# Decoder layer on eight cores: the query and key of each decay level share one 104-row tile, the whole-range decays ride along in one product, and the constants come in three pieces

## The chip, the cores and the metric

The kernel runs on all 8 cores of one Trainium2 chip. Each core works by itself; nothing is exchanged on the chip. The metric is the device time in microseconds of the slowest core, the median of several executions. Lower is better.

## The reference

One step of one hybrid decoder layer in float32. Two groups of heads work side by side: HGRN2 (8 heads, state 128x128) and a sliding-window attention (16 query heads, 4 key/value heads of 64, window 128, T5 bias, learned sinks). Then an output projection and a SwiGLU feed-forward layer (2048 to 5632 to 2048). The inputs are a prompt of 256 tokens and 8 sample sequences of 4 tokens. The part that the change touches is the HGRN2 scan:

```python
b = jnp.cumsum(lfc, axis=2)                       # running sum of log decays
o_inter = jnp.einsum('bhtk,bhkv->bhtv', qc * jnp.exp(b), state)
diff = b[:, :, :, None, :] - b[:, :, None, :, :]
decay = jnp.where(causal, jnp.exp(jnp.where(causal, diff, 0.0)), 0.0)
a = jnp.einsum('bhtk,bhtsk,bhsk->bhts', qc, decay, kc)
o_intra = jnp.einsum('bhts,bhsv->bhtv', a, vc)
new_state = (jnp.exp(b_last[:, :, 0, :])[..., None] * state
             + jnp.einsum('bhsk,bhsv->bhkv', kc * jnp.exp(b_last - b), vc))
```

## The kernel before

**Tiling.** A core owns 40 tokens (`OWN`): 32 of the prompt and 8 of two sample sequences. It also forms the keys and values of the tokens ahead of them, so its projections run over token tiles of 128.

**The stream of weights.** All weights come as 196 slabs of 128x2048 floats (1 MB each), in the order in which they are used. For slab `i`, SyncE (SP) issues the load into one of six `raw` buffers, ScalarE (ACT) rounds it into `wh` (`high(i)`, L463), VectorE (DVE) makes the remainder `wl = raw - wh` (`low(i)`, L742), and TensorE (PE) multiplies with both. PE runs the slab either with the full token tiles (24 matmuls, L1101 and L1105; slabs 0 to 11 and 36 to 43) or with the own tokens alone (8 matmuls of 512 columns, L1113 and L1116). High and low part of the own tokens lie in one stationary tile of 104 columns (`STAT`): 0 to 39 and 64 to 103.

**The order.** Each engine has a written-out program: a loop over the slabs, and ahead of slab `i` the small work of `at(i)` (ACT, DVE, POOL) or `before(i)` (PE). Engines meet by semaphores alone. An engine works strictly in order, so an instruction that waits holds everything behind it.

**The small work around the change.** At `before(21)` PE sums the log decays of the own tokens from the start of their sequence (`start_sums`, L1174); ACT takes the exponent into `w_b` at `at(24)`. At `before(27)`, behind the attention scores, `whole_decays` (L1212) multiplies `w_b` with three unit columns of `const`, which picks the last token of each of the three sequences: the decay over the whole range, turned. ACT copies it into `dec` (L576).

The decays between two tokens are factored over five levels (1, 2, 4, 8, 16 tokens) for each half of the heads, which makes ten units `u`. A unit is: a sum on PE (`level_sums`, L1184, 40x512), its exponent on ACT (L616), two products on DVE (`q_lv` L936, `k_lv` L937), eight transposes on PE (`level_turned`, L1273), one copy on ACT (`lv_t`, L622), four matmuls on PE (`level_products`, L1282), mask and sum on DVE (L947, L954). Unit `u` is spread over steps 32+u to 38+u. PSUM banks 4 and 5 take turns for the sums and the products, banks 6 and 7 for the transposes. At `before(37)` the decayed query is turned (`own_q_turned`, L1289).

**The constants.** `const` (128x1538) holds identity, triangular masks, the 0/1 matrices of the sums, masks, and the bias and sink selectors. SP loads it behind slab 3 and ahead of the four loads of the inputs in natural order (512 KB each) and slab 4. POOL copies the 0/1 matrices into `sums01`. `bias_by_distance` (L1153 to L1155, `before(5)`) reads the selectors.

## Time and profile before

| | us |
|---|---|
| median of three runs | 732.54 (732.13 to 735.19) |
| the profiled execution | 731.86 |
| its span, slowest core (core 4) | 730.0 |
| its span, fastest core (core 1) | 723.1 |
| busy in core 4: PE, PEld, DVE, ACT | 570.8, 371.4, 567.4, 470.4 |

The span runs from the first to the last instruction of a core; the profiled execution's time is 1.86 us longer than its longest span. PE is the matmul stream, PEld the loads of stationary tiles, which overlap it. All times below are counted from the start of the span. A busy share of the whole span says little here, as the kernel has stages with different limits.

### The profile page before, as it was taken

How to read it: one execution, taken by the hardware profiler on the slowest of the kernel's cores; microseconds unless marked ns; L12 is line 12 of the kernel's file. 1: busy time of each engine (PE TensorE's matmuls, PEld its weight loads, DVE VectorE, ACT ScalarE, POOL GpSimd, SP SyncE). 2: the span in 40 equal slices, each digit the busy share in tenths (PEclk: the TensorE clock that was granted, in tenths of full speed). 3: DMA queues.
4: the chain of work that ended last, by engine and by line, in shares of the span. 5: the costliest groups of instructions: out<-in, count | busy, mean ns of one | idle time of the engine just before them, and what ended most of it. 6: DMA issues, size and time to landing. Idle time of an engine off the chain costs nothing.

```text
span 730.0 us, 6618 instructions; the slowest of 8 cores (723.1 to 730.0 us)
## 1 busy us (share of the span) xinstructions
PE 570.8 (78%) x2411; PEld 371.4 (51%) x2411; DVE 567.4 (78%) x448; ACT 470.4 (64%) x407; POOL 17.9 (2%) x32
## 2 busy tenths in 40 slices
PE   4959986898999996886978776677777758666775
PEld 3737654565677764543655443344434435343433
DVE  3625897968577776898998978888888878777777
ACT  4357785859355367688765656777666766666664
POOL 1201000000000010000000000000000000000000
PEclk9979998779799999799998989999999989999999
DMA  8998878888453698999999999999999999999993
GB/s 212 295 332 269 264 249 298 273 260 285 132 173 116 178 290 251 284 317 343 343 331 323 325 328 331 345 348 341 331 331 344 344 349 335 325 350 345 342 331 119
DMA packets 34360, 213.23 MB, mean 292 GB/s; under 512 B 5741, under 2 KB 6445, under 8 KB 9832
## 3 DMA queue, kind: packets, MB, share of 16 engines
q1 hardware_dynamic: 32744, 207.59, 86.3%
q0 software_dynamic: 1584, 5.23, 2.8%
q8 instruction: 19, 0.31, 0.2%
q14 instruction: 13, 0.11, 0.1%
HBM read 210.79 MB, written 2.90 MB: 293 GB/s over the span
## 4 chain that ended last, share of the span: by engine, by line
DMA 37%; PE 26%; DVE 20%; ACT 8%; issue 6%; SPq 2%; DVEq 0%; ACTq 0%
DMA raw<-in_weights 37%; DVE wl L742 15%; PE bank L1101 7%; ACT wh L463 7%; PE bank L1105 3%; PE bank L1116 3%; PE bank L1113 2%; PE bank L1139 1%; PE bank L1127 1%; PE bank L1164 1%; PE bank L1136 1%; DVE reg_s L1008 1%; PE bank L1273 1%; PE bank L1124 1%; SPq L320 1%
## 5 line engine op out<-in xcount | busy, mean ns | idle before, releaser
L742 DVE TENSOR_TENSOR wl<-raw,wh 128x2048 fp32r<-128x2048 f32 x192 | 438.0, 2288 | 115.4 <-ACT wh L463 90.4
L463 ACT ACTIVATE wh<-raw 128x2048 fp32r<-128x2048 f32 x191 | 362.9, 1910 | 155.4 <-DMA raw<-in_weights 134.2
L1116 PE MATMUL bank<-wl,own_s 128*104 128x512 f32 x448 | 138.6, 434 | 77.2 <-DVE wl L742 77.0
L1116 PEld LDWEIGHTS bank<-wl,own_s 128*104 128x104 f32 x448 | 74.3, 181 | 136.6 <-DVE wl L742 116.3
L1113 PE MATMUL bank<-wh,own_s 128*104 128x512 f32 x448 | 135.6, 428 | 8.1 <-ACT wh L463 8.0
L1101 PE MATMUL bank<-wh,reg_x 128*128 128x512 f32 (+1 forms) x320 | 85.1, 422 | 20.9 <-ACT wh L456 9.3
L1113 PEld LDWEIGHTS bank<-wh,own_s 128*104 128x104 f32 x448 | 77.9, 181 | 42.7 <-ACT wh L463 8.9
L1101 PEld LDWEIGHTS bank<-wh,reg_x 128*128 128x128 f32 (+1 forms) x320 | 61.4, 196 | 39.3 <-ACT wh L456 9.3
L1127 PE MATMUL bank<-wl,reg_x 128*104 128x512 f32 x144 | 42.6, 419 | 27.4 <-DVE wl L742 27.4
L1127 PEld LDWEIGHTS bank<-wl,reg_x 128*104 128x104 f32 x144 | 22.4, 172 | 46.9 <-DVE wl L742 41.3
L1124 PE MATMUL bank<-wh,reg_x 128*104 128x512 f32 x144 | 41.4, 411 | 5.5 <-DVE ga L760 5.4
L1105 PE MATMUL bank<-wl,reg_x 128*128 128x512 f32 (+1 forms) x160 | 39.7, 390 | 0.0
L1124 PEld LDWEIGHTS bank<-wh,reg_x 128*104 128x104 f32 x144 | 24.2, 174 | 17.4 <-DVE ga L760 5.8
L1105 PEld LDWEIGHTS bank<-wl,reg_x 128*128 128x128 f32 (+1 forms) x160 | 28.9, 181 | 7.6
L476 ACT ACTIVATE parts<-bank 40x512 f32<-40x512 f32 x28 | 16.5, 589 | 9.1 <-PE bank L1116 8.8
L622 ACT ACTIVATE lv_t<-bank 128x320 f32<-128x320 f32 x10 | 4.3, 433 | 26.1 <-PE bank L1273 26.1
L936 DVE TENSOR_TENSOR reg_h<-qa,qb 40x512 f32<-40x512 f32 x10 | 6.8, 681 | 10.9 <-PE bank L1273 9.6
L1139 PE MATMUL bank<-wl,reg_x 128*104 128x512 f32 x32 | 9.4, 415 | 7.0 <-DVE wl L742 7.0
L1136 PE MATMUL bank<-wh,own_s 128*104 128x512 f32 x32 | 11.3, 486 | 3.6 <-DVE own_s L992 3.6
L1139 PE MATMUL bank<-wl,own_s 128*104 128x512 f32 x32 | 10.6, 461 | 2.4 <-DVE wl L742 2.4
L760 DVE TENSOR_TENSOR ga<-bank,parts 40x512 f32<-40x512 f32 x13 | 8.8, 677 | 3.9 <-issue 3.9
L616 ACT ACTIVATE qb<-bank 40x512 f32<-40x512 f32 x10 | 5.9, 587 | 7.8 <-PE bank L1184 7.7
(280 smaller groups left out, 437.4 us busy)
## 6 DMA issues: line engine op xcount, KB each, us to landing
raw<-in_weights SPq DMA_DIRECT2D x191, 1024.0 KB, 13.9
reg_h<-in_x_a SPq DMA_DIRECT2D x4, 256.0 KB, 9.3
raw<-in_weights SPq DMA_DIRECT2D x4, 256.0 KB, 7.5
reg_h<-in_x_b SPq DMA_DIRECT2D x4, 256.0 KB, 9.8
reg_s<-in_state_in POOLq DMA_DIRECT2D x2, 512.0 KB, 8.1
sample_state<-reg_s POOLq DMA_DIRECT2D x2, 512.0 KB, 10.7
const<-in_c_all SPq DMA_DIRECT2D x1, 769.0 KB, 19.2
qa<-in_n_a SPq DMA_DIRECT2D x1, 512.0 KB, 21.0
```

Source lines behind the costliest of these rows:

```text
L463: nc.scalar.activation(wh[:, i % WH, :], raw[:, i % RAW, :], ACT.Copy).then_inc(high_done, 1)
L476: nc.scalar.activation(parts[0:OWN, n % 2, :], bank[b][LOW:STAT, :], ACT.Copy).then_inc(s["lo_done"], 1)
L742: tt(wl[:, i % WL, :], raw[:, i % RAW, :], wh[:, i % WH, :].bitcast(F32), ALU.subtract).then_inc(low_done, 1)
L760: ins = tt(to, bank[b][0:OWN, :], parts[0:OWN, n % 2, :], ALU.add)
L1101: mm(out[t], x[t][:, 4 * q + k, rows[t]], hi[:, k, :], start=(q == 0 and k == 0 and x is xh), stop=False)
L1105: ins = mm(out[t], xh[t][:, 4 * q + k, rows[t]], lo[:, k, :], start=False, stop=(q == 3 and k == 3))
L1113: mm(bank[b][0:STAT, :], own_s[:, slot[4 * q + k], :], hi[:, k, :], start=(q == 0 and k == 0), stop=False)
L1116: ins = mm(bank[b][0:STAT, :], own_s[:, slot[4 * q + k], :], lo[:, k, :], start=False, stop=(q == 3 and k == 3))
L1124: mm(bank[n][0:STAT, :], stat, hi[:, n, :], start=first, stop=False)
L1127: ins = mm(bank[n][0:STAT, :], stat, lo[:, n, :], start=False, stop=False)
L1136: mm(bank[n][0:STAT, :], stat[:, 4 * half + k, :], hi[:, k, :], start=False, stop=False)
L1139: ins = mm(bank[n][0:STAT, :], stat[:, 4 * half + k, :], lo[:, k, :], start=False, stop=(half == 1 and k == 3))
```

## The change

Four edits, made together:

1. **Stacked units.** ACT copies the key into rows 64 to 103 of the query's tile `qa` (at step 21). The 0/1 matrix of each level is doubled, so that one level sum gives 104 rows with the same 40 sums at rows 0 and 64. One exponent, one product (`p_lv`), four transposes of 104 rows and one copy of 416 columns follow per unit. The four matmuls of `level_products` stay as they are.
2. **Banks and steps.** The sums use bank 4 alone and the products bank 5 alone. The sum of unit `u` moves from step 32+u to 33+u, the mask from 38+u to 37+u.
3. **Whole decays.** `start_sums` has three more columns, so that the exponent gives 43 rows, the last three being the whole-range decays; they are turned together with the query (`own_q_turned`, 43 columns a head) and copied into `dec` at step 39. `whole_decays` and its copy are gone.
4. **Constants.** `const` shrinks to 128x843. The selectors (`first`, 128x452) and the 0/1 matrices (`sums_f`, 128x584) are loaded from POOL's queue at the start, into free columns of `parts`. `line` moves into `parts` too, so DVE waits at step 19 until it has been sent.

```diff
-    sums = np.zeros((OWN, 1 + len(LEVELS), OWN))
-    sums[:, 0] = same_o & (so <= to)
+    sums = np.zeros((OWN, N_SUMS), np.float32)
+    sums[:, 0:OWN] = same_o & (so <= to)
+    sums[:, OWN:OWN + 1 + SB] = seq[:OWN][:, None] == np.arange(1 + SB)[None, :]
...
-        sums[:, 1 + n] = same_o & (up | down)
+        for at0 in (LOW + PAIR * n, 2 * LOW + PAIR * n):
+            sums[:, at0:at0 + OWN] = same_o & (up | down)
...
-        w_lv, q_lv, k_lv = (t.rearrange("p (n c) -> p n c", n=2) for t in (qb[:, :], lf[0], reg_s[:, 1, :]))
+        w_lv, p_lv = (t.rearrange("p (n c) -> p n c", n=2) for t in (qb[:, :], lf[0]))
+        sums_f = parts[:, 0:2, :].rearrange("p n c -> p (n c)")[:, 3 * P:3 * P + N_SUMS]
+        line = parts[0:BH, 3, 0:LINE]
+        first = parts[:, 2, 0:N_FIRST]
...
-            pool.wait_ge(s["const_in"], 16)
+            pool.dma_start(first, c_first).then_inc(s["first_c"], 16)
+            pool.dma_start(sums_f, c_sums).then_inc(s["sums_in"], 16)
+
+            pool.wait_ge(s["first_c"], 16)
             pool.wait_ge(s["sink_in"], 16)
-            nc.gpsimd.tensor_copy(sums01[:, :], const[:, C_SUMS:C_SUMS + N_SUMS]).then_inc(s["sums_set"], 1)
-            mul(sink[:, 1:1 + KVH], const[0:BH, C_KMASK:C_KMASK + KVH], sink[:, 0:1].broadcast_to([BH, KVH]), ALU.mult)\
+            pool.wait_ge(s["sums_in"], 16)
+            nc.gpsimd.tensor_copy(sums01[:, :], sums_f).then_inc(s["sums_set"], 1)
+            mul(sink[:, 1:1 + KVH], first[0:BH, C_KMASK:C_KMASK + KVH], sink[:, 0:1].broadcast_to([BH, KVH]), ALU.mult)\
                 .then_inc(s["sink_spread"], 1)
...
-                        ins = nc.scalar.activation(w_b[0:OWN, BLK * n:BLK * n + BLK], bank[6 + n][0:OWN, :], ACT.Exp)
+                        ins = nc.scalar.activation(w_b[0:OWN + 1 + SB, BLK * n:BLK * n + BLK],
+                                                   bank[6 + n][0:OWN + 1 + SB, :], ACT.Exp)
                     ins.then_inc(s["wb_done"], 1)
+                if i == 21:
+                    act.wait_ge(s["lf_done"], 2)
+                    nc.scalar.activation(qa[LOW:STAT, :], ka[0][0:OWN, :], ACT.Copy).then_inc(s["k_stacked"], 1)
...
-                if i == 30:
-                    act.wait_ge(s["dec_done"], 1)
-                    nc.scalar.activation(dec[:, :, :], bank[1][:, 0:AH * (1 + SB)]
-                                         .rearrange("p (h n) -> p h n", h=AH), ACT.Copy).then_inc(s["dec_copied"], 1)
...
-                        act.wait_ge(s["qw_done"], u - 1)
-                        act.wait_ge(s["kw_done"], u - 1)
-                    nc.scalar.activation(w_lv[0:OWN, u % 2, :], bank[4 + u % 2][0:OWN, :], ACT.Exp).then_inc(s["e_exp"], 1)
+                        act.wait_ge(s["pw_done"], u - 1)
+                    nc.scalar.activation(w_lv[0:PAIR, u % 2, :], bank[4][0:PAIR, :], ACT.Exp).then_inc(s["e_exp"], 1)
...
-                    nc.scalar.activation(lv_t[:, u % 2, :], bank[6 + u % 2][:, 0:8 * OWN], ACT.Copy).then_inc(s["lvt_a"], 1)
+                    nc.scalar.activation(lv_t[:, u % 2, :], bank[6 + u % 2][:, 0:4 * PAIR], ACT.Copy).then_inc(s["lvt_a"], 1)
...
-                    nc.scalar.activation(qt_t[:, :, :], turned, ACT.Copy).then_inc(s["qt_copied2"], 1)
+                    nc.scalar.activation(dec[:, :, :], turned[:, :, OWN:OWN + 1 + SB], ACT.Copy)
+                    nc.scalar.activation(qt_t[:, :, :], turned[:, :, 0:OWN], ACT.Copy).then_inc(s["qt_copied2"], 1)
...
+                    dve.wait_ge(s["line_out"], 16)
...
-                    cols = slice(BLK * half, BLK * half + BLK)
-                    tt(q_lv[0:OWN, u % 2, :], qa[0:OWN, cols], w_lv[0:OWN, u % 2, :], ALU.mult).then_inc(s["qw_done"], 1)
-                    tt(k_lv[0:OWN, u % 2, :], ka[0][0:OWN, cols], w_lv[0:OWN, u % 2, :], ALU.mult).then_inc(s["kw_done"], 1)
-                if 0 <= i - 38 < UNITS:
-
-                    u = i - 38
+                    dve.wait_ge(s["k_stacked"], 1)
+                    tt(p_lv[0:PAIR, u % 2, :], qa[0:PAIR, BLK * half:BLK * half + BLK], w_lv[0:PAIR, u % 2, :], ALU.mult)\
+                        .then_inc(s["pw_done"], 1)
+                if 0 <= i - 37 < UNITS:
...
-                if u >= 2:
-                    pe.wait_ge(s["e_exp"], u - 1)
+                if u:
+                    pe.wait_ge(s["e_exp"], u)
                 else:
                     pe.wait_ge(s["sum_done"], 4)
-                mm(bank[4 + u % 2][0:OWN, :], sums01[:, OWN * (1 + lv):OWN * (2 + lv)], own_lf[:, BLK * half:BLK * half + BLK],
+                mm(bank[4][0:PAIR, :], sums01[:, LOW + PAIR * lv:LOW + PAIR * (lv + 1)], own_lf[:, BLK * half:BLK * half + BLK],
...
-            def whole_decays():
-
-                pe.wait_ge(s["wb_done"], 1)
-                pe.wait_ge(s["kt_copied"], 1)
-                for h in range(AH):
-                    ins = mm(bank[1][:, (1 + SB) * h:(1 + SB) * (h + 1)], w_b[0:OWN, P * h:P * h + P],
-                             const[0:OWN, C_LAST:C_LAST + 1 + SB], start=True, stop=True)
-                ins.then_inc(s["dec_done"], 1)
...
-                pe.wait_ge(s["qw_done"], u + 1)
-                pe.wait_ge(s["kw_done"], u + 1)
-                for n, a in enumerate((q_lv, k_lv)):
-                    for h in range(4):
-                        at0 = OWN * (4 * n + h)
-                        ins = turn(bank[6 + u % 2][:, at0:at0 + OWN], a[0:OWN, u % 2, P * h:P * h + P], id_own)
+                pe.wait_ge(s["pw_done"], u + 1)
+                for h in range(4):
+                    ins = turn(bank[6 + u % 2][:, PAIR * h:PAIR * h + PAIR], p_lv[0:PAIR, u % 2, P * h:P * h + P],
+                               ident[0:PAIR, 0:PAIR])
...
-                if u >= 2:
-                    pe.wait_ge(s["s_masked"], u - 1)
+                if u:
+                    pe.wait_ge(s["s_masked"], u)
                 for h in range(4):
-                    q, k = lv_t[:, u % 2, OWN * h:OWN * h + OWN], lv_t[:, u % 2, OWN * (4 + h):OWN * (4 + h) + OWN]
-                    ins = mm(bank[4 + u % 2][LOW:STAT, OWN * h:OWN * h + OWN], k, q, start=True, stop=True)
+                    q, k = (lv_t[:, u % 2, PAIR * h + at0:PAIR * h + at0 + OWN] for at0 in (0, LOW))
+                    ins = mm(bank[5][LOW:STAT, OWN * h:OWN * h + OWN], k, q, start=True, stop=True)
...
-                    ins = turn(bank[0][:, OWN * h:OWN * h + OWN], w_b[0:OWN, P * h:P * h + P], id_own)
+                    ins = turn(bank[0][:, (OWN + 1 + SB) * h:(OWN + 1 + SB) * (h + 1)], w_b[0:OWN + 1 + SB, P * h:P * h + P],
+                               ident[0:OWN + 1 + SB, 0:OWN + 1 + SB])
...
-                if 0 <= i - 32 < UNITS:
-                    level_sums(i - 32)
+                if 0 <= i - 33 < UNITS:
+                    level_sums(i - 33)
```

What this does to the order on PE, at three places. First, steps 26 to 28: the last scores of the attention, then slabs 27 and 28. L1224 and L1225 (in the kernel after: L1223 and L1224) are the scores, L1113 and L1116 (after: L1121 and L1124) the slabs. Before:

```order
L1225 MATMUL bank<-reg_s,ga 32x264
L1224 MATMUL bank<-reg_s,ga 128x168
L1225 MATMUL bank<-reg_s,ga 32x264
L1212 MATMUL bank<-const,reg_h 128x3 x8
L1113 MATMUL bank<-wh,own_s 104x512 x4
L1116 MATMUL bank<-wl,own_s 104x512 x4
L1113 MATMUL bank<-wh,own_s 104x512 x4
```

After:

```order
L1224 MATMUL bank<-reg_s,ga 32x264
L1223 MATMUL bank<-reg_s,ga 128x168
L1224 MATMUL bank<-reg_s,ga 32x264
L1121 MATMUL bank<-wh,own_s 104x512 x4
L1124 MATMUL bank<-wl,own_s 104x512 x4
L1121 MATMUL bank<-wh,own_s 104x512 x4
```

The eight matmuls of `whole_decays` between the scores and slab 27 are gone.

Second, steps 32 to 34, from the end of the turned probabilities (L1237; after: L1236) to the start of the attention values (L1255; after: L1254), and below them the end of the values and slab 34. Before, the sums of units 0 and 1 (L1184) stand ahead of slabs 32 and 33, and that of unit 2 behind the values:

```order
L1237 MATMUL bank<-const,reg_h 40x128
L1184 MATMUL bank<-own_lf,sums 40x512
L1113 MATMUL bank<-wh,own_s 104x512 x4
L1116 MATMUL bank<-wl,own_s 104x512 x4
L1184 MATMUL bank<-own_lf,sums 40x512
L1113 MATMUL bank<-wh,own_s 104x512 x4
L1116 MATMUL bank<-wl,own_s 104x512 x4
L1255 MATMUL bank<-reg_h,kv_a 64x2x32
...
L1260 MATMUL bank<-ga,kv_a 64x2x8
L1184 MATMUL bank<-own_lf,sums 40x512
L1113 MATMUL bank<-wh,own_s 104x512 x4
L1116 MATMUL bank<-wl,own_s 104x512 x4
```

After, where the sums are L1192:

```order
L1236 MATMUL bank<-const,reg_h 40x128
L1121 MATMUL bank<-wh,own_s 104x512 x4
L1124 MATMUL bank<-wl,own_s 104x512 x4
L1192 MATMUL bank<-own_lf,sums 104x512
L1121 MATMUL bank<-wh,own_s 104x512 x4
L1124 MATMUL bank<-wl,own_s 104x512 x4
L1254 MATMUL bank<-reg_h,kv_a 64x2x32
...
L1259 MATMUL bank<-ga,kv_a 64x2x8
L1192 MATMUL bank<-own_lf,sums 104x512
L1121 MATMUL bank<-wh,own_s 104x512 x4
L1124 MATMUL bank<-wl,own_s 104x512 x4
```

Unit 0's sum now stands where unit 1's stood, and unit 1's sum behind the attention values.

Third, one unit's share of a step in the stage of the values (step 37): sum, transposes, products, and the turned query. Before:

```order
L1105 MATMUL bank<-wl,reg_x 128x512 x8
L1184 MATMUL bank<-own_lf,sums 40x512
L1273 MATMUL bank<-const,reg_h 128x40 x4
L1273 MATMUL bank<-const,reg_s 128x40 x4
L1282 MATMUL bank<-lv_t 40x40 x4
L1289 MATMUL bank<-const,reg_h 128x40 x8
L1101 MATMUL bank<-wh,reg_x 128x512 x16
L1105 MATMUL bank<-wl,reg_x 128x512 x8
```

After:

```order
L1113 MATMUL bank<-wl,reg_x 128x512 x8
L1192 MATMUL bank<-own_lf,sums 104x512
L1269 MATMUL bank<-const,reg_h 128x104 x4
L1279 MATMUL bank<-lv_t 40x40 x4
L1286 MATMUL bank<-const,reg_h 128x43 x8
L1109 MATMUL bank<-wh,reg_x 128x512 x16
L1113 MATMUL bank<-wl,reg_x 128x512 x8
```

Eight transposes of 40 columns became four of 104, the sum gives 104 rows in place of 40, and the turned query has 43 columns a head.

## Rows read from the trace of the kernel before

**Rows 1.** Stretches of core 4: busy us (instructions) of each engine, clock, DMA share, GB/s

```profile
20.00:40.00 20.00, 16.27 (x71) 12.82 (x69) 10.95 (x11) 6.11 (x6) 4.50 (x7) 1.00 1.00 289
...
220.00:240.00 20.00, 20.00 (x120) 15.75 (x120) 15.01 (x20) 12.13 (x13) 0.00 (x0) 1.00 0.46 136
...
600.00:700.00 100.00, 72.43 (x279) 42.81 (x277) 76.75 (x35) 63.75 (x35) 0.00 (x0) 1.00 1.00 341
```

**Rows 2.** Cores: span, mean granted clock of TensorE

```profile
core 1: 723.1 us, clock 0.955
...
core 4: 730.0 us, clock 0.939
```

**Rows 3.** Timeline of PE, core 1: start us, us; the whole decays, the HGRN2 output

```profile
150.61 3.57 PE L1212 MATMUL bank<-const,reg_h 40*128 40x3 f32 x16
...
266.23 0.41 PE L1314 MATMUL bank<-reg_h,kv_b 40*40 40x128 f32 x2
```

**Rows 4.** Timeline of PE, core 4: the HGRN2 output

```profile
269.37 0.41 PE L1314 MATMUL bank<-reg_h,kv_b 40*40 40x128 f32 x2
```

**Rows 5.** Chain that ended last (core 4), up to 60 us: start us, us, what

```profile
14.69 28.54 DMA raw<-in_weights
```

**Rows 6.** The chain in the stage of the values, one unit

```profile
212.57 1.81 PE bank L1105 x8
214.38 0.23 PE bank L1184
214.62 0.62 PE bank L1273 x8
215.24 0.43 PE bank L1282 x8
```

**Rows 7.** The chain around the whole decays

```profile
154.98 2.29 PE bank L1212 x16
...
160.98 0.02 ACT parts L476
```

**Rows 8.** Timeline of DVE there: the last instruction of the softmax shift

```profile
157.82 0.16 DVE L808 TENSOR_TENSOR ast<-sinks,ast 128x5 f32<-128x5 f32 x1
```

**Rows 9.** Timeline of PE: transposes of 128 columns at full clock, one between them

```profile
172.26 0.27 PE L1232 MATMUL bank<-const,reg_h 128*128 128x128 f32 x1
...
172.48 0.27 PE L1232 MATMUL bank<-const,reg_h 128*128 128x128 f32 x1
```

**Rows 10.** Timeline of ACT and DVE in a unit; in brackets idle before, releaser

```profile
207.71 0.44 ACT L622 ACTIVATE lv_t<-bank 128x320 f32<-128x320 f32 x1 [3.81 <-PE bank L1273]
207.81 0.68 DVE L936 TENSOR_TENSOR reg_h<-qa,qb 40x512 f32<-40x512 f32 x1 [1.61 <-PE bank L1273]
...
209.83 0.32 DVE L954 TENSOR_TENSOR kv_b<-kv_b,kv_a 40x160 f32<-40x160 f32 x1
```

**Rows 11.** ACT, a copy of 1024 columns: busy us, mean ns

```profile
L537 ACT ACTIVATE own_lf<-reg_h 64x1024 fp32r<-64x1024 f32 x1 | 1.0, 1037 | 0.0
```

**Rows 12.** Timeline of ACT: the root of step 24 and its wait

```profile
135.72 0.21 ACT L555 ACTIVATE qrs<-qrs 40x8 f32<-40x8 f32 x1 [1.00 <-DVE qrs L765]
```

**Rows 13.** Timeline behind the attention values, steps 34 and 35

```profile
190.51 0.59 ACT L616 ACTIVATE qb<-bank 40x512 f32<-40x512 f32 x1 [7.73 <-PE bank L1184]
190.70 2.29 DVE L742 TENSOR_TENSOR wl<-raw,wh 128x2048 fp32r<-128x2048 f32 x1
...
195.71 1.09 PE L1116 MATMUL bank<-wl,own_s 128*104 128x512 f32 x4
...
197.18 1.89 ACT L463 ACTIVATE wh<-raw 128x2048 fp32r<-128x2048 f32 x1
```

**Rows 14.** Stretches of core 4 around the scores and the decays

```profile
150.00:154.00 4.00, 4.00 (x17) 1.73 (x16) 3.83 (x3) 2.84 (x2) 0.00 (x0) 1.00 1.05 290
154.00:158.00 4.00, 4.00 (x22) 3.24 (x23) 2.85 (x8) 0.19 (x1) 0.00 (x0) 0.78 0.88 233
158.00:162.00 4.00, 4.00 (x10) 2.66 (x10) 0.95 (x1) 1.02 (x2) 0.00 (x0) 0.50 0.86 242
```

67 lines of the change are left out of this document (33 added, 34 removed).

## The prediction

> **What bounds the kernel now.** I read the stretches of the span first, since the busy shares of the whole say nothing about a stage. The reader is to see three regimes in [rows 1]. From 20 to 40 us the DMA engines are at a share of 1.00 and PE has room: the head is bound by transfers. From 220 to 240 us PE is busy for all of its 20 us, the DMA engines at 0.46, DVE at 15.01 of 20: the stage of the values is bound by PE. From 600 to 700 us the DMA share is 1.00 at 341 GB/s and no engine is full: the feed-forward part is bound by the weights, and no edit touches it.
>
> What is won before that last regime should arrive whole at the end. The cores show it. Core 1 spans 723.1 us and core 4 730.0 [rows 2]. Core 1 starts the HGRN2 output at 266.23 [rows 3], core 4 at 269.37 [rows 4]: from there they need 456.9 and 460.6 us. So the end follows that point about one for one, with a scatter of some 4 us that belongs to the cores. Everything below is a sum of what moves on the path up to about 269 us.
>
> The chain of core 4, the slowest, says where that path runs. In the head it is the transfer of slab 4, issued at 14.69 and landed 28.54 us later [rows 5]; PE's slab 4 follows it. In the stage of the values it is PE without a gap: two parts of a slab, then the level's sum (0.23), its eight transposes (0.62) and its products (0.43), and the next slab [rows 6]. The row of transposes stands for nine such, one in each of nine steps between 194 and 256 us. Around 155 us it is PE again: the sixteen halves of the whole decays, 2.29 us, then slab 27, then ACT at 160.98 [rows 7].
>
> **The change part by part.**
>
> *Whole decays gone.* On the path they are 2.29 us in core 4 [rows 7] and 3.57 in core 1 [rows 3]. What would be late next is the softmax: DVE ends its shift at 157.82 + 0.16 = 157.98 [rows 8]. ACT's part of slab 27, now at 160.98, would come at 160.98 - 2.29 = 158.69, still behind it by 0.7. So the 2.29 come off whole. I take -2.3. Below: if the next limit were already the softmax in its row, 160.98 - 157.98 = 3.0 could be won at most. Above: 1.2, if what moves forward runs at half clock (a rival, below). The three extra columns in sum, exponent and transposes change no row count worth naming (43 for 40).
>
> *Eight transposes into four.* Now 0.62 for eight of 40 columns: 0.078 each [rows 6]. Transposes with 128 output columns start 0.22 apart for two, 0.11 each [rows 9]. For 104 columns I go between the two by the columns: 0.078 + 64/88 x 0.032 = 0.10, so 0.40 for four, 0.2 saved. Nine on the path: -1.8. Ends: at 0.11 each 0.44, which saves 1.6; at 0.078 each 0.31, which saves 2.8; nothing, if the 0.62 is handing over between engines and not the transposes.
>
> *The sums have 104 stationary columns for 40.* They still stream 512 columns (0.23). The wider load may cost what 64 more columns cost a transpose, 0.02. Eight on the path: 0 to 0.3, I take +0.1.
>
> *DVE's second product, the exponent, the copy.* DVE loses ten instructions of 0.68, but it stood idle 1.61 before the first one, waiting for PE's transposes [rows 10]; PE's slab covers it. Worth 0. ACT's copy grows from 320 to 416 columns, 0.44 x 416/320 = 0.57, in a step where ACT idled 3.81 before it [rows 10]. Only at step 36 does the path run through ACT: PE's first transposes, copy, a sigmoid, slab 36, the attention's copy. There the copy adds 0.1, and the exponent of unit 2, whose sum now comes one step later, may stand just ahead of it (0.59 if wholly in the way). I take +0.2, between 0.1 and 0.7.
>
> *One bank for the sums, one for the products.* New waits: a sum for the exponent of the unit before, a product for the mask of the unit before. The mask is done at 209.83 + 0.32 = 210.15 and the next products start at 215.24 [rows 6, 10]: 5.1 us of room in a step of a whole slab, so 0. Without this cover each unit would pay for mask, sum and hand-overs, about 1 us.
>
> *Sum of unit 1 behind the attention values.* The exponent of unit 1 now waits for the sum behind the values, where that of unit 2 stood, and ACT's slab 35 is queued behind it, then DVE's. By the rows: exponent from 190.51 for 0.59, 1.89 for ACT's slab, 2.29 for DVE's [rows 13], so 195.3; PE wants it at 195.71 [rows 13]. Hidden with 0.4 to spare. If PE is faster there, it isn't: then the wait eats what PE gains, up to 2 us. I take 0.
>
> *Stacking the key.* One copy of 1024 columns on ACT, 1.04 us [rows 11], ahead of slab 21. ACT idled 1.00 before the root of step 24, for DVE [rows 12]. Covered; 0 to +0.1.
>
> *DVE's wait at step 19* for the sent bias line: by the code the line is made at step 7 and POOL's send of it is followed by nothing that waits for step 19, so twelve slabs cover it. 0.
>
> *Constants.* Slab 4 lands when all bytes ahead of it have. SP's `const` loses 695 columns of 512 bytes, POOL's two loads bring 1036: 341 more, 0.175 MB. At the 289 GB/s of that stretch [rows 1] this is +0.6. The other answer is that POOL's queue is a free one, or is served while the engines still idle at the start: then only SP's 0.356 MB count, -1.2. The DMA share of 1.00 [rows 1] speaks for the first. Upper end +1.0, if shorter rows move a half slower. The Trainium skill ("DMA: Bandwidth & Descriptors", section "Issuing engines are not separate DMA queues") says that transfers started by SyncE, ScalarE or GpSimd end up on the same 16 DMA engines and interleave. By that rule the head pays the 0.6, by the other reading it gains 1.2; the trace's full share agrees with the rule.
>
> Sum: -2.3 - 1.8 + 0.1 + 0.2 + 0.6 = -3.2 us. The profiled execution took 731.86, so 728.7. The median of the runs is 0.7 above that execution: 732.54 - 3.2 = 729.3. For a measurement, a change under 0.5% (3.7 us) can't be told from none here; the forecast lies just inside.
>
> **The rivals.**
>
> *The clock stays up (bigger gain).* The granted clock of core 4 is 1.00 during the scores, falls in the stretch that holds the decays (0.78) and is 0.50, which is 1.2 GHz, at 158 to 162 [rows 14]. Slab 27 takes 160.98 - 154.98 - 2.29 = 3.7 us [rows 7]; eight matmuls at full clock take 1.81 [rows 6]. The decays have 3 moving columns each, next to no work in 2.29 us. If it is they that bring the clock down, slab 27 saves 1.9 more, and slab 28, at half clock for another 1.0 us at least, 0.5: -2.4, so 732.54 - 5.6 = 726.9. Against it: core 1 took 3.57 for the same decays, more than half as much again, so its clock was down before them, and the scores would still do it. The Trainium skill ("TensorE: Matmul & The Clock Gate", Part 1) says that the throttled state is the default and that activity releases it; by that rule a stretch of nearly empty matmuls works like idle time. Chance 0.25.
>
> *The clock does not follow, or the transposes are not cheaper (less gain).* If the half-clock stretch stays where it is, 2.3 us of dense work move from full clock into it, and half of the gain is lost: -2.0 in all, 730.5. If four transposes cost as much as eight: -1.4, 731.1. For it: the clock's falls sit at other places in core 1 than in core 4. Chance 0.25.
>
> *The single banks bind (slower).* The place is the nine unit steps from 194 to 256 us. It decides once a mask or exponent lies over 5 us later than now. At 1 us a unit this is +9, with the rest 732.54 - 3.2 + 9 = 738.3. Against it: the 5.1 us of room. Chance 0.05.
>
> **How the numbers follow.** The forecast has 0.45, with a range of its own of 728.0 to 730.4, and its rivals the chances above. The 80% range runs from the clock rival with a cheaper transpose (729.3 - 2.4 - 1.0 = 725.9) to the case that loses half of the decays' gain and all of the transposes', 732.54 - 0.2 = 732.3, rounded down to 732.0. Faster by over 0.5% means under 728.9: the clock rival and about a third of the forecast's own range, 0.40. Slower by over 0.5%: 0.05. The rest, 0.55, is within.
>
> **What the profile after would show.** Right: scores followed at once by slab 27, no decays, the slab about 2.3 us earlier in core 4; four transposes in the chain at 0.40; DVE and ACT still idle in the value steps; slab 4 landing near 43.8; the HGRN2 output of core 4 at 266.2; 457 to 461 us behind it. Wrong: a clock of 1.00 on slab 27, slab 4 under 43.0, a wait of PE for `w_lv` or a mask inside the value steps, slab 35 waiting for DVE.

## The result, and the profile after

The kernel after takes 726.8 us (median of 14 runs) against 732.72 us of the kernel before (14 runs beside them): ratio 0.9919, 95% interval 0.9896 to 0.9943, which is 5.9 us less (4.2 to 7.6). Forecast were 729.3 us within 725.9 to 732.0. The time lies in the range; the gain is 5.9 where the likeliest case said 3.2. Every ratio here is taken from the fast executions alone, those in which neither die of the chip was held at a lower clock than the other, so it can differ from the quotient of two medians. The experiments ran later, each beside new runs of the kernel before (medians 736.08 to 737.06 us), and their ratios are against those. The profiled execution took 723.31 us, the least of the 14, so its trace flatters the kernel by about 3.5 us.

The cores, as before in [rows 2]: span and mean granted clock.

```profile
core 1: 721.3 us, clock 0.955
...
core 3: 721.5 us, clock 0.949
core 4: 721.4 us, clock 0.949
```

PE of core 4 behind the scores, which answers to [rows 7] (start us, us):

```profile
154.19 0.63 PE L1224 MATMUL bank<-reg_s,ga 64*32 64x264 f32 x2
154.75 1.18 PE L1121 MATMUL bank<-wh,own_s 128*104 128x512 f32 x4
155.76 1.09 PE L1124 MATMUL bank<-wl,own_s 128*104 128x512 f32 x4
156.69 1.09 PE L1121 MATMUL bank<-wh,own_s 128*104 128x512 f32 x4
```

The decays are gone, and slab 27 takes 156.69 - 154.75 = 1.94 us where it took 3.7. The stretches of core 4, in the columns of [rows 14], first those of that group and then the next two:

```profile
154.00:158.00 4.00, 4.00 (x18) 2.56 (x18) 3.04 (x9) 1.11 (x2) 0.00 (x0) 1.00 0.93 242
158.00:162.00 4.00, 3.56 (x16) 2.12 (x14) 4.00 (x2) 3.97 (x10) 0.00 (x0) 1.00 1.01 287
...
166.00:170.00 4.00, 2.85 (x10) 2.11 (x10) 2.46 (x2) 3.99 (x4) 0.00 (x0) 0.54 1.02 301
170.00:174.00 4.00, 4.00 (x16) 3.05 (x15) 4.00 (x4) 2.82 (x6) 0.00 (x0) 0.61 0.96 305
```

The granted clock is 1.00 (2.4 GHz) where it was 0.78 and 0.50 before; but from 166 to 170 us it is 0.54, where the kernel before had this (same columns):

```profile
166.00:170.00 4.00, 2.61 (x11) 1.41 (x9) 3.41 (x7) 3.98 (x8) 0.00 (x0) 1.00 0.91 332
170.00:174.00 4.00, 2.85 (x19) 2.30 (x19) 2.46 (x2) 3.99 (x4) 0.00 (x0) 1.00 0.76 227
```

One unit of core 4, PE (answers to [rows 6]) and then the loads of stationary tiles:

```profile
209.34 0.40 PE L1192 MATMUL bank<-own_lf,sums 128*104 128x512 f32 x1
209.57 0.52 PE L1269 MATMUL bank<-const,reg_h 104*128 104x104 f32 x4
210.03 0.50 PE L1279 MATMUL bank<-lv_t 128*40 128x40 f32 x8
210.45 3.90 PE L1109 MATMUL bank<-wh,reg_x 128*128 128x512 f32 x16
...
209.34 0.56 PEld L1269 LDWEIGHTS bank<-const,reg_h 104*128 104x128 f32 x4
```

From start to start: sum 0.23, transposes 0.46, products 0.42. The load of the transposes starts with the sum's stream (209.34). Before, it did not; the same loads of the kernel before, in core 4, with the idle time ahead of them in brackets:

```profile
214.00 0.11 PEld L1184 LDWEIGHTS bank<-own_lf,sums 128*40 128x40 f32 x1
214.55 0.32 PEld L1273 LDWEIGHTS bank<-const,reg_h 40*128 40x128 f32 x4 [0.43 <-issue]
214.79 0.33 PEld L1273 LDWEIGHTS bank<-const,reg_s 40*128 40x128 f32 x4
215.16 0.38 PEld L1282 LDWEIGHTS bank<-lv_t 128*40 128x40 f32 x8
```

The HGRN2 output of core 4 (answers to [rows 4]), and ACT's part of slab 4, which shows when the slab had landed (answers to [rows 5]):

```profile
263.15 0.41 PE L1312 MATMUL bank<-reg_h,kv_b 40*40 40x128 f32 x2
...
43.06 1.91 ACT L470 ACTIVATE wh<-raw 128x2048 fp32r<-128x2048 f32 x1 [9.01 <-DMA raw<-in_weights]
```

One core is not enough to read this change, so the starts on PE were taken from the timelines of all eight cores; the table has the mean length of each stretch in us, and the cores in which the last one was longer by 1.6.

| kernel | scores to slab 27 | to turned probabilities | to slab 34 | to slab 36 | slab 36 to 44 | cores with +1.6 |
|---|---|---|---|---|---|---|
| before | 7.5 | 15.1 | 17.9 | 9.1 | 56.9 | 6 |
| after | 4.4 | 14.9 | 17.9 | 8.9 | 54.2 | 1 |
| e1 | 4.2 | 14.9 | 17.6 | 9.7 | 55.7 | 0 |
| e2 | 6.9 | 15.2 | 17.8 | 9.2 | 56.9 | 6 |
| e3 | 6.8 | 15.5 | 18.0 | 9.0 | 54.8 | 4 |
| e4 | 10.1 | 15.2 | 18.1 | 9.0 | 57.1 | 7 |
| e7 | 4.3 | 18.7 | 17.8 | 9.4 | 56.3 | 3 |
| e8 | 6.7 | 15.2 | 18.0 | 9.5 | 55.7 | 0 |
| e9 | 6.9 | 15.1 | 18.0 | 9.2 | 56.4 | 0 |
| e10 | 4.4 | 15.2 | 18.0 | 9.3 | 56.6 | 0 |
| e11 | 4.4 | 15.5 | 17.3 | 9.5 | 54.0 | 0 |
| e12 | 4.2 | 14.1 | 17.5 | 9.8 | 54.0 | 0 |

Here +1.6 means that the high part of slab 36 took 5.5 us and not 3.9. Each line of the table is one profiled execution, and executions of the same code differ. Up to slab 34, e12 runs the code of the kernel after, and it has 14.1 and 17.5 where that has 14.9 and 17.9. With the decays in place, the first column is 7.5 in the kernel before and 6.7 to 6.9 in e2, e3, e8 and e9.

From the scores to slab 44 the kernel after is 3.1 + 0.5 + 2.6 = 6.2 us shorter, and nothing is given back behind it: the HGRN2 output follows slab 44 by 12.7 us in both, and the end follows the output by 458.9 and 458.4. Ahead of the scores the cores of the kernel after are 1.3 us earlier on average (147.7 for 149.0); no run here shows an edit that does this.

### The profile page after: what moved, and what is told of

It reads as the page before. It is cut to its first block, busy times and chain, and to the rows that moved or that the text cites. A ratio compares the mean times of both kernels' runs of the same rounds, so it can differ in the third digit from the quotient of the medians.

```text
span 721.5 us, 6500 instructions; the slowest of 8 cores (713.3 to 721.5 us)
## 1 busy us (share of the span) xinstructions
PE 563.7 (78%) x2355; PEld 363.7 (50%) x2355; DVE 560.7 (78%) x438; ACT 472.7 (66%) x408; POOL 18.9 (3%) x34
## 4 chain that ended last, share of the span: by engine, by line
DMA 37%; PE 25%; DVE 21%; ACT 8%; issue 5%; SPq 3%; DVEq 0%; ACTq 0%
DMA raw<-in_weights 37%; DVE wl L749 17%; PE bank L1109 7%; ACT wh L470 7%; PE bank L1113 3%; PE bank L1124 3%; PE bank L1121 2%; PE bank L1147 2%; SPq L349 1%; PE bank L1172 1%; PE bank L1144 1%; PE bank L1135 1%; DVE reg_s L1016 1%; SPq L334 1%; SPq L324 1%
## 5 line engine op out<-in xcount | busy, mean ns | idle before, releaser
L1124 PE MATMUL bank<-wl,own_s 128*104 128x512 f32 x448 | 135.2, 425 | 76.5 <-DVE wl L749 76.0
L1124 PEld LDWEIGHTS bank<-wl,own_s 128*104 128x104 f32 x448 | 72.0, 177 | 136.2 <-DVE wl L749 117.0
L1121 PE MATMUL bank<-wh,own_s 128*104 128x512 f32 x448 | 133.0, 421 | 7.4 <-ACT wh L470 7.2
L1121 PEld LDWEIGHTS bank<-wh,own_s 128*104 128x104 f32 x448 | 76.1, 177 | 42.7 <-ACT wh L470 9.6
L1135 PEld LDWEIGHTS bank<-wl,reg_x 128*104 128x104 f32 x144 | 22.2, 171 | 46.0 <-DVE wl L749 40.6
L1113 PE MATMUL bank<-wl,reg_x 128*128 128x512 f32 (+1 forms) x160 | 39.8, 391 | 0.2 <-DVE wl L749 0.2
L1113 PEld LDWEIGHTS bank<-wl,reg_x 128*128 128x128 f32 (+1 forms) x160 | 28.8, 180 | 8.2 <-DVE wl L749 0.6
L622 ACT ACTIVATE qb<-bank 104x512 f32<-104x512 f32 x10 | 6.0, 598 | 26.3 <-PE bank L1192 26.2
L944 DVE TENSOR_TENSOR reg_h<-qa,qb 104x512 f32<-104x512 f32 x10 | 6.9, 687 | 15.2 <-ACT qb L622 15.2
L1144 PE MATMUL bank<-wh,own_s 128*104 128x512 f32 x32 | 10.6, 461 | 2.9 <-DVE own_s L1000 2.9
L1147 PE MATMUL bank<-wl,own_s 128*104 128x512 f32 x32 | 10.6, 461 | 2.5 <-DVE wl L749 2.5
L1135 PE MATMUL bank<-wl,own_s 128*104 128x512 f32 x32 | 9.8, 431 | 1.9 <-DVE wl L749 1.9
L1147 PEld LDWEIGHTS bank<-wl,reg_x 128*104 128x104 f32 x32 | 4.7, 168 | 11.8 <-DVE wl L749 10.8
## 6 DMA issues: line engine op xcount, KB each, us to landing
qa<-in_n_a SPq DMA_DIRECT2D x1, 512.0 KB, 17.5
```

The lines of the kernel that those rows point to most:

```text
L1113: ins = mm(out[t], xh[t][:, 4 * q + k, rows[t]], lo[:, k, :], start=False, stop=(q == 3 and k == 3))
L1121: mm(bank[b][0:STAT, :], own_s[:, slot[4 * q + k], :], hi[:, k, :], start=(q == 0 and k == 0), stop=False)
L1124: ins = mm(bank[b][0:STAT, :], own_s[:, slot[4 * q + k], :], lo[:, k, :], start=False, stop=(q == 3 and k == 3))
L1135: ins = mm(bank[n][0:STAT, :], stat, lo[:, n, :], start=False, stop=False)
L1144: mm(bank[n][0:STAT, :], stat[:, 4 * half + k, :], hi[:, k, :], start=False, stop=False)
L1147: ins = mm(bank[n][0:STAT, :], stat[:, 4 * half + k, :], lo[:, k, :], start=False, stop=(half == 1 and k == 3))
```

## The experiments

The theory after the result: (a) the decays cost their own length, on average over the cores 3.1 us and not the 2.3 of core 4; (b) a unit is 0.2 cheaper; (c) in most cores slab 36 no longer runs at half clock, which nobody had in the sum; (d) the constants cost nothing. The rivals: the decays' gain is the clock's, the units' gain is one of count alone, and the constants took part of it.

**e1, the decays alone.** Edit 3 put on the kernel before:

```diff
+    sums[:, OWN:OWN + 1 + SB] = seq[:OWN][:, None] == np.arange(1 + SB)[None, :]
...
-                    whole_decays()
```

> The kernel before with edit 3 alone: the whole decays ride along in the sums, the exponent and the turned query; units, banks and constants as before. (For lack of memory the bias line lies in a free part of another tile, with the wait of DVE at step 19 that the change has too.) Theory A, the row's own length: the step from the scores to slab 27 shrinks by the length of the decays' row, 2.3 to 3.6 us a core, mean 3.1 over the eight cores, nothing else moves, and the run is 2.5 to 3.5 us faster (ratio 0.9955 to 0.9965). Theory B, the clock: the nearly empty matmuls bring the clock down, so slabs 27 and 28 run at 2.4 GHz without them and 2 us more are won: ratio 0.993. Theory C: the softmax becomes the limit and under 1.5 us are won.

731.76 us, ratio 0.9932 (0.9902 to 0.9962). The stretch up to slab 27 falls to 4.2, and slab 36 to 44 is 55.7 in all eight cores. The time is what theory B expected (0.993), but not for its reason. Six of the eight cores do run slab 27 at full clock, yet from slab 27 to the turned probabilities the mean is 14.9 against 15.1, because the clock falls later in some of them: single cores need 13.4 to 18.1. What came on top of the row's own length stands at slab 36, where no theory had looked, and part of it is paid back ahead of it (9.7 for 9.1): from slab 27 to slab 44, e1 takes 1.1 us less than the kernel before.

**e2, the constants alone.** Edit 4 put on the kernel before, with loads as large as those of the kernel after:

```diff
+            pool.dma_start(first, c_first).then_inc(s["first_c"], 16)
+            pool.dma_start(sums_f, c_sums).then_inc(s["sums_in"], 16)
```

> The kernel before with edit 4 alone: the constants in three pieces, with the number of bytes of the changed kernel (the 0/1 matrices padded to 584 columns, the padding unused). Theory A of the prediction: slab 4 lands 0.6 us later by its bytes, all else as before, ratio 1.001. Rival: POOL's loads are served in time that would else be idle, slab 4 lands up to 1.2 us earlier, ratio 0.998. Third: neither, the start of ACT's slab 4 has the mean over cores of before (43.6 us) within 0.4 us.

736.36 us, ratio 0.9996 (0.9974 to 1.0017). ACT begins slab 4 at 45.3 on average in the two kernels with the constants apart (e2, e3) and at 44.9 in the two without (e1, e4), on the same chip; single cores lie between 43.0 and 47.5. So the +0.6 can't be told from nothing; the -1.2 has no support.

**e3, all but the decays.** The kernel after, with `whole_decays` and its copy put back as they were.

> The changed kernel with edit 3 undone: the whole decays as a product of their own again, stacked units, single banks and split constants kept. If the edits add up, the stage of the values is as short as in the changed kernel (54.2 us from slab 36 to slab 44 in the mean over cores, before 56.9), the step from the scores to slab 27 as long as before (7.5 us), and the run is slower than the changed kernel by 3 us and faster than before by 3 (ratio 0.996). If the clock on slab 36 is what the stage won, and the decays far ahead of it decide that clock, the stage is 56 to 57 us again and the ratio 0.999.

735.16 us, ratio 0.9966 (0.9938 to 0.9995), as expected if the edits add up (0.996). The units save alone: slab 36 to 44 is 54.0 in four cores, 55.65 in four. That half of the cores pay at slab 36, between the one of the kernel after and the six of the kernel before, suggests that the units have a part in it too.

**e4, the decays twice.**

```diff
-                for h in range(AH):
+                for h in 2 * list(range(AH)):
```

> The kernel before with the product of the whole decays done twice in a row (same result): its suspected cost doubled. Theory A: it costs what the row says, 2.3 to 3.6 us more between the scores and slab 27, ratio 1.004. Theory B, the clock: all cores now meet slab 27 at 1.2 GHz, 1.5 us more on those that did not before, ratio 1.006. Theory C, hidden: ratio 1.000.

739.56 us, ratio 1.0033 (1.0011 to 1.0055). PE of core 0:

```profile
153.32 6.98 PE L1212 MATMUL bank<-const,reg_h 40*128 40x3 f32 x32
```

Scores to slab 27 takes 10.1 where before has 7.5 (6.9 in e2, on this chip). From the start of the decays to slab 27 it is 5.9 on average against 2.6 in e2: the second set costs at least what the first did, and nothing covers it. The ratio is near theory A's 1.004.

**e7, the decays at another place.** The kernel before, with the decays ahead of slab 30 and their copy on ACT one step later:

```diff
-                if i == 30:
+                if i == 31:
                     act.wait_ge(s["dec_done"], 1)
...
                     attention_scores()
-                    whole_decays()
+                if i == 30:
+                    whole_decays()
```

> The kernel before with its whole decays computed ahead of slab 30 in place of slab 27 (their copy one step later, ahead of slab 32). Same instructions, another place: there the granted clock is mostly back at 1.00 and PE waits for VectorE's part of each slab. Theory P (the decays cost what they take because the place behind the scores has no cover): scores to slab 27 falls from 7.5 to 4.4 us as in the run with the decays merged, the decays take 2.3 or less at slab 30 and PE's wait there covers some 1 us of them, time -1.0 to -3.0 us. Theory A (the row's own length is on the path wherever it stands between slabs 27 and 34): scores to slab 27 -3.1, slab 30 +2.3 to +3.1, time 0 to -0.8 us.

736.62 us, ratio 0.9991 (0.996 to 1.0022). The stretch up to slab 27 falls by 3.2, and the next one grows by 3.5. ACT of core 3 shows why:

```profile
157.75 1.91 ACT L463 ACTIVATE wh<-raw 128x2048 fp32r<-128x2048 f32 x1
162.82 0.19 ACT L576 ACTIVATE dec<-bank 128x24 f32<-128x24 f32 x1 [3.16 <-PE bank L1212]
163.03 1.28 ACT L581 ACT_TABLE_LOAD   x1
```

ACT was ready for the softmax at 159.7 and waited 3.16 for the decays to copy them. Theory A has the time right, for another reason than the one it gives: besides PE's row (1.9 to 2.2 us a core here) it was ACT's wait, which holds back the softmax and the slabs behind it. Whether PE's waits at slab 31 would have covered the row with the copy placed further back is only argued; no run has that order.

**e8, the waits ahead of slab 36 filled.** The kernel before, with seven more sums that are overwritten:

```diff
-                mm(bank[4 + u % 2][0:OWN, :], sums01[:, OWN * (1 + lv):OWN * (2 + lv)], own_lf[:, BLK * half:BLK * half + BLK],
-                   start=True, stop=True).then_inc(s["e_done"], 1)
+                for _ in range(1 + {3: 2, 4: 5}.get(u, 0)):
+                    ins = mm(bank[4 + u % 2][0:OWN, :], sums01[:, OWN * (1 + lv):OWN * (2 + lv)], own_lf[:, BLK * half:BLK * half + BLK],
+                             start=True, stop=True)
+                ins.then_inc(s["e_done"], 1)
```

> The kernel before with the level sum of unit 3 written three times in place of once and that of unit 4 six times (the same result each time): seven more matmuls of 512 columns, 0.23 us each, ahead of slabs 35 and 36, where PE otherwise waits 0.4 and 1.4 us. Theory F (the granted clock falls at slab 36 because of PE's light work and its wait of 1.4 us ahead of it): slab 36 at full clock in all cores, slab 36 to 44 at 55.7 in all eight in place of 57.3 in most, and the end 0 to 1.2 us earlier, as slab 36 starts at most 0.2 later. Rival G (the fall belongs to the whole stretch since the attention values, and a few matmuls do not move it): 57.3 in six of eight cores as before, time 0 to +0.5.

735.75 us, ratio 0.9987 (0.9961 to 1.0013). Core 0 of the kernel before, and its clock in the last stretch:

```profile
199.92 5.53 PE L1101 MATMUL bank<-wh,reg_x 128*128 128x512 f32 x16 [1.38 <-ACT reg_s L600]
```

```profile
196.00:200.00 4.00, 2.62 (x24) 1.77 (x22) 1.08 (x3) 3.97 (x5) 0.00 (x0) 1.00 0.52 219
200.00:204.00 4.00, 4.00 (x11) 3.12 (x12) 3.96 (x5) 3.99 (x5) 0.00 (x0) 0.58 0.24 43
```

The same of e8:

```profile
200.60 3.96 PE L1101 MATMUL bank<-wh,reg_x 128*128 128x512 f32 x16 [0.20 <-ACT reg_s L600]
```

```profile
196.00:200.00 4.00, 4.00 (x25) 2.47 (x26) 1.29 (x2) 3.97 (x4) 0.00 (x0) 1.00 0.49 207
200.00:204.00 4.00, 3.79 (x23) 3.06 (x24) 3.74 (x4) 3.97 (x6) 0.00 (x0) 1.00 0.26 35
```

PE's busy time ahead of slab 36 rises from 2.62 to 4.00 of 4 us, the wait from 1.38 falls to 0.20, and the clock stays at 1.00: 55.7 in all eight cores. Theory F holds, but for the start of slab 36, which is 0.4 later and not 0.2, so that 1.2 less 0.4 is left, which the timing can't tell from nothing. The seven sums fill the wait and make the work ahead of it denser at once, so e8 does not say which of the two counts. The wait by itself is not enough: core 4 of the kernel after waits 1.28 there and keeps its clock.

```profile
196.44 3.92 PE L1109 MATMUL bank<-wh,reg_x 128*128 128x512 f32 x16 [1.28 <-ACT reg_s L607]
```

The Trainium skill ("TensorE: Matmul & The Clock Gate", section "HAM oscillation — how this bites in real kernels") tells of a kernel in which PE's waits for DMA let the gate throttle again, so that the matmuls behind them start at the low clock. The waits of its example are longer than the 1.38 us here; the direction agrees with this trace, 5.53 us behind the wait and 3.96 without it.

**e5 and e6, the rows and the count of the transposes, first try.** e5 is the kernel before with 104 rows of the source in each transpose, e6 the kernel after with each transpose in two pieces:

```diff
-                        ins = turn(bank[6 + u % 2][:, at0:at0 + OWN], a[0:OWN, u % 2, P * h:P * h + P], id_own)
+                        ins = mm(bank[6 + u % 2][:, at0:at0 + OWN], a[0:STAT, u % 2, P * h:P * h + P],
+                                 ident[0:STAT, 0:OWN], start=True, stop=True)
```

> The kernel before, but each of the eight transposes of a unit reads 104 rows of its source in place of 40 (the additional rows meet zeros in the moving tile, so the result is the same). Count (eight), moving columns (40) and everything else stay. Theory R (in the units, part of what the change won is a hand-over: a stationary load of 40 rows waits until the matmul ahead of it is through, one of 104 rows does not): from the start of a unit's sum to its first transpose 0.23 in place of 0.33 us, from the first transpose to the next slab about 0.45 per unit in place of 0.61 plus the gap of 0.43 that stands ahead of the transposes in the load queue; nine units, slab 36 to slab 44 shorter by 0.1 to 0.25 each, 0.9 to 2.2 us in all. Theory C (the number of transposes is what costs): 0.62 for eight as before, sum to transposes 0.33, slab 36 to 44 unchanged at 55.7 or 57.3 by core, time 0 +- 0.3 us.

> The kernel after, but each of its four transposes of a unit is made in two pieces from the same 104-row stationary tile, with 64 and 40 moving columns: eight matmuls again, with the same 104 columns a head in all. Theory C (the count of transposes costs): 0.08 for each of four more, +0.3 a unit, slab 36 to 44 from 54.0 to 56.7, time +2.8 us. Theory R (the rows of the stationary load decide the hand-over, and the pieces overlap): +0 to +0.1 a unit, slab 36 to 44 at 54.0 to 55.0, time +0 to +1.

e5: 755.46 us, ratio 1.0187 (1.0109 to 1.0265); e6: 748.48 us, 1.0125 (1.0062 to 1.0187). Both theories miss, as the experiment had a fault: these are products with an identity and no longer transposes, and a float32 product makes two passes. Core 3 of e5:

```profile
208.42 0.40 PE L1184 MATMUL bank<-own_lf,sums 128*40 128x512 f32 x1
208.66 0.98 PE L1273 MATMUL bank<-const,reg_h 104*128 104x40 f32 x8
```

Eight passes stand where four stood, and slab 36 to 44 takes 67.1 us in e5 and 66.6 in e6. Not all of that is the passes: in both profiles two cores ran at an unusual clock (see the last section), and one of them, core 7, is the slowest. One part of e5 is clean, as the moving columns stayed 40: from the sum to the first pass 0.24, where 40 rows leave 0.33.

**e9, 104 rows, as transposes.** The kernel before, again with eight transposes:

```diff
-                        ins = turn(bank[6 + u % 2][:, at0:at0 + OWN], a[0:OWN, u % 2, P * h:P * h + P], id_own)
+                        ins = turn(bank[6 + u % 2][:, at0:at0 + STAT], a[0:STAT, u % 2, P * h:P * h + P],
+                                   ident[0:STAT, 0:STAT])
```

> The kernel before, its eight transposes of a unit kept as transposes, each from 104 rows of its source in place of 40 (the additional columns of a result are overwritten by the next transpose or not read). Eight passes of 104 rows. The transposes of 104 rows in the kernel after take 0.45 us for four, 0.11 each, those of 40 rows before 0.62 for eight with their hand-over. Theory R (the rows set both: a load of 104 rows starts while the sum still streams, so sum to transposes falls from 0.33 to 0.23, but a pass of 104 rows costs 0.11 in place of 0.07): eight passes take 0.9, a unit goes from 1.59 to 1.75 us, slab 36 to 44 longer by 1.2 to 1.6, time +1.5 us. Theory C (only the count of passes costs, rows nothing): a unit unchanged at 1.59 or shorter by the 0.1 of the hand-over, slab 36 to 44 at 55.7 or 57.3 less up to 0.8, time 0 to -0.8.

737.46 us, ratio 0.9987 (0.9953 to 1.002). Core 3:

```profile
207.12 0.40 PE L1184 MATMUL bank<-own_lf,sums 128*40 128x512 f32 x1
207.36 0.52 PE L1273 MATMUL bank<-const,reg_h 104*128 104x104 f32 x4
207.71 0.52 PE L1273 MATMUL bank<-const,reg_s 104*128 104x104 f32 x4
208.16 0.50 PE L1283 MATMUL bank<-lv_t 128*40 128x40 f32 x8
```

Sum to transposes 0.24, four transposes to the next four 0.35 (0.09 each), eight in 0.80. Theory R has both signs right: the hand-over is 0.09 shorter and a pass dearer, by 0.02 (0.09 against 0.07). But this edit changes two things at once, the rows of the stationary tile and the moving columns of the identity (104x104 in the row above, 40x40 before), as do the passes of 128 by 128 in [rows 9] with their 0.11. So the 0.02 can't be given to the rows alone. Slab 36 to 44 is 56.4 in all eight cores, 0.7 above the 55.7 of a core at full clock, half of what R expected. That none of the eight pays the 1.6 may go with e8, as PE has a little more to do ahead of slab 36; but e5 has still more to do there, and three of its cores pay.

**e10, the four transposes twice.** The kernel after, `for h in 2 * list(range(4))`.

> The kernel after, with the four transposes of each unit made twice, the second time over the first (same result). So eight passes of 104 rows, as in the run above, on the side of the kernel after. If the price of a pass is the one of the row (four in 0.45 us), a unit grows by 0.45, slab 36 to 44 from 54.0 to 57.6, and with the unit ahead of it the time by 4.0 us; if most of the 0.45 is one hand-over for all four, by under 0.2 a unit, 1.6 in the stage and under 2 us in all.

733.01 us, ratio 0.994 (0.9908 to 0.9972). Slab 36 to 44 is 56.6 against 54.0: 2.5 us for 32 more passes, 0.08 each. That lies between the two expectations: of the 0.46 for four, about 0.32 are passes, which leaves 0.14 for the hand-over to the products.

**e11 and e12, the kernel after with filled waits.** e11 puts three sums that are overwritten ahead of slabs 30, 31 and 32 each, two ahead of slab 35 and five ahead of slab 36; e12 only the last two.

```diff
+            def filler(n):
+                for _ in range(n):
+                    mm(bank[4][0:PAIR, :], sums01[:, LOW:LOW + PAIR], own_lf[:, 0:BLK], start=True, stop=True)
```

> The kernel after with additional matmuls of 104x512 whose result is overwritten: three each ahead of slabs 30, 31 and 32, two ahead of slab 35, five ahead of slab 36, 0.23 us each at full clock, all where PE waits for ScalarE or VectorE in its profile (1.99 at slab 31, 1.14, 1.33 at slab 36). Theory F (PE's waits bring the granted clock down, and the work behind them pays): slabs 30 to 31 and the turned probabilities run at full clock, from slab 27 to the turned probabilities 13.4 us in all cores (as in the one core of the profile after that kept its clock) in place of 14.9 on average, slab 36 to 44 at 54.04 in all eight; time -0.5 to -1.5 against the kernel after. Rival: the matmuls are in the way where PE is a little late, and the clock falls behind the turned probabilities as before: 0 to +1.5.

> The kernel after with two additional matmuls of 104x512 ahead of slab 35 and five ahead of slab 36 (their result is overwritten), and none further ahead, where in the run above they stood in the way: from slab 27 to slab 36 that run took 42.25 us on average against 41.69 of the kernel after. Theory F: slab 36 to 44 at 54.04 in all eight cores, slab 34 to 36 longer by at most 0.3 us, slab 27 to 34 as in the kernel after (32.8); ratio to the kernel before 0.990 to 0.993, no difference to the kernel after (0.9919) that these rounds can tell, since only one of its eight cores paid the 1.6 us. Rival: the seven matmuls delay slab 36 by over 0.5 us, then the ratio is 0.993 or above.

e11: 730.49 us, ratio 0.9895 (0.9848 to 0.9942); e12: 731.72 us, 0.9931 (0.991 to 0.9952). Neither can be told from the kernel after (0.9919). Slab 36 to 44 is 54.0 in all eight cores of both, but slab 34 to 36 is 0.6 and 0.9 longer, so the rival of e12 holds. Core 0 of e12:

```profile
188.88 1.05 PE L1187 MATMUL bank<-own_lf,sums 128*104 128x512 f32 x2
...
195.56 3.91 PE L1109 MATMUL bank<-wh,reg_x 128*128 128x512 f32 x16 [0.86 <-ACT reg_s L607]
```

The two ahead of slab 35 start before the clock has risen behind the attention values. They take 0.86 to the start of the real sum, and ACT's exponent and the unit behind it come later by as much. Ahead of slabs 30 to 32 theory F fails: no core needs less than 15.2 us to the turned probabilities, where it expected 13.4 in all. The mean is 15.5 against 14.9, which the scatter of single executions (14.1 in e12) does not let one call longer. A faster kernel did not come out of it.

## Why the prediction was right in its range, and what it missed

*What bounds the kernel* held. All that was won ahead of the HGRN2 output arrived: core 4 has it at 263.15, and needs 721.4 - 263.15 = 458.3 from there, inside the 457 to 461 expected. The output itself is 3.1 earlier than the 266.2 expected.

*Whole decays gone, -2.3.* The mechanism was right, the size was not. Over the cores 3.1 (7.5 to 4.4), and e4 gives about the same a second time. The 2.3 came from the chain of one core; [rows 3] had 3.57 for the same row in core 1, and was used as evidence on the clock only. The row's length is the clock's: from its start to slab 27 it takes 3.50 in the five cores whose clock had fallen ahead of it (core 1: 0.50 from 150 to 154 us), 2.29 to 2.58 in the other three, and 1.87 in cores that keep 1.00 throughout (three in e2 and e3). In e2, e3, e8 and e9 the mean is 2.6, so about 0.5 of the 3.1 is that one execution. The upper bound of 3.0 from the softmax was no bound: the shift ended at 157.81 in core 4, and ACT took its part of slab 27 at 156.89, ahead of it; its table load for the softmax began at 159.31.

*Clock rival (chance 0.25).* It happened in cores 4, 6 and 7 and was then lost; in the other five the clock fell during the scores, as the prediction had argued against this rival. Slab 27 took 1.94 in core 4 in place of 3.7. But the clock fell at 166 instead, so that the low half of slab 31 and the turned probabilities ran at 1.2 GHz (2.04 and 2.2 us, where before had 1.17 and 1.1). ACT's next slab was 4.1 us earlier, and slab 32 only 2.5. Over eight cores the stretch from slab 27 to the turned probabilities went from 15.1 to 14.9: hardly anything of the 2.4 that this rival added. What came of the clock came 40 us further on. That the result, 726.8, lies next to this rival's 726.9 is luck. The 3.0 between forecast and trace are 0.8 of the decays, 1.0 at slab 36, 0.6 of the constants that did not come, and 0.7 between slabs 27 and 36.

*The clock at slab 36: not in the forecast at all.* This is the missing step. In the kernel before, six of eight cores ran most of the high part of slab 36 at half clock, 5.53 us against 3.93; the profile after has one such core. Worth 1.6 x 5/8 = 1.0 on average. e8 shows that denser work and a filled wait ahead of that slab take this cost away. Both edits change which cores pay. With the decays behind the scores (before, e2, e3, e4) 23 of 32 cores paid, without them (after, e1) 1 of 16; with them at slab 30 (e7) 3 of 8.

The traces also show through what the work at 155 us can reach the clock at 200 us: the moment at which the clock comes back behind the attention values. Core 0 of the kernel before in stretches of 0.4 us, in the columns of [rows 14]:

```profile
193.20:193.60 0.40, 0.40 (x2) 0.29 (x1) 0.40 (x1) 0.00 (x0) 0.00 (x0) 0.50 0.00 0
193.60:194.00 0.40, 0.40 (x3) 0.20 (x2) 0.30 (x1) 0.00 (x0) 0.00 (x0) 0.77 0.00 0
194.00:194.40 0.40, 0.40 (x3) 0.12 (x1) 0.00 (x0) 0.00 (x0) 0.00 (x0) 1.00 0.00 0
```

So it came back at 193.8, 6.1 us ahead of slab 36. Read in this way, the 40 cores with the old units and no fillers (before, e1, e2, e4, e7) split without an exception: the 22 in which the clock came back 5.6 to 6.3 us ahead of slab 36 paid, the 18 in which it came back 1.2 to 5.5 us ahead did not. Without the decays at 155 us all eight cores of e1 are in the second group. With the stacked units (after, e3) it is another span: five cores with 5.3 to 5.9 paid, three with 4.6 to 4.9 and eight with 6.1 to 6.4 did not. Why the stacked units change the span, and why a clock that came back earlier was safe there, stays open. In e8 to e12, with their fillers or more passes, no core paid; in e5 three did.

*Transposes -1.8, sums +0.1.* Together -1.7 forecast. In cores at full clock, slab 36 to 44 went from 55.7 to 54.04: -1.66, with the ninth unit just ahead of it. The parts were off: four transposes take 0.46 and not 0.40, so the transposes alone give 0.16 a unit; the hand-over ahead of them gives 0.10 (0.33 to 0.23), and one sum more stands in the stretch. The count of passes costs (e10: 0.08 for each), and a pass of 104 rows and 104 columns costs 0.02 more than one of 40 and 40 (e9).

*Step 36, +0.2.* Slab 34 to 36 is 0.3 shorter on average, not longer. In core 4 the exponent (191.23 to 191.83) stood right ahead of the copy as feared; PE still waited 1.28 for the attention's copy at slab 36, 1.38 before.

*Single banks, sum behind the values, key, step 19: 0.* These held. ACT and DVE idle in the unit steps (3.89 and 2.14 ahead of the unit's exponent and product), and PE waits for neither. One sign that the prediction listed as wrong did appear: slab 35 waits for DVE, 0.49 in core 4. It came with a PE that was faster there (its clock rose earlier), and the stretch did not grow by it.

*Constants, +0.6.* Not seen. Core 4 began slab 4 at 43.06 (before 43.26; forecast near 43.8), e2 stands at 0.9996. The scatter of ACT's start on slab 4, 41.6 to 47.5 us over the cores of before, after and e1 to e4, is several times the term; a sign can't be given.

The sum with what was measured: -3.09 - 1.66 - 0.98 - 0.49 (slab 27 to 36) + 0 = -6.22, against 5.9 (4.2 to 7.6) by the timing. The -0.49 has no cause shown: it is within what executions of the same code differ by. By themselves e1 (-5.0) and e3 (-2.5) add up to 7.5, each with over 2 us of uncertainty.

## What to carry to other kernels

Read the length of a row that is to go in all cores, and the granted clock beside it, before it becomes a term: here it was 2.29 in the one on the chain and 3.1 on average, and 1.87 to 3.50 by the clock. Look for every place where dense work follows light work and a wait of PE, as the clock may cost there in some cores and not in others; an edit far ahead can decide it. Doubling and removing the same row (e4, e1) sorts its own length from that. Filling the wait kept the clock up at slab 36, but cost time where the filling did not fit into the wait at the clock that held then (e12).
